# More first products ahead of the gates, sixteen gelu slots, and other quotas for one token tile's rows

## The chip, the cores and the metric

The kernel runs on one core of a Trainium2 chip. The core has a matrix engine (TensorE, PE in the profile, with its weight loads as PEld), a vector engine (VectorE, DVE), a scalar engine (ScalarE, ACT), GpSimd (POOL) and a queue for transfers (SyncE, SP). The metric is the device time of one execution in microseconds (us). Before the change three runs took 1689.63, 1690.52 and 1690.55 us, median 1690.52 us.

## The reference, cut to what matters

One layer is computed for 512 tokens of width 1024: first attention, a convolution branch and projections, then a retrieval from 16384 single-neuron experts. The change touches only the retrieval:

```python
scores = jnp.einsum('thpd,pnd->thpn', q, sub_keys)       # 8 heads, two lists of 128 keys
# top 16 of each list, top 16 of their sums: e_idx (t, 8, 16) and softmax gates (t, 8, 16)
ue = jnp.take(u_tab, e_idx, axis=0)                       # rows of 1024
a = jnp.einsum('thkd,td->thk', ue, x)
wgt = jax.nn.gelu(a) * gates
out = jnp.einsum('thk,thkd->td', wgt, jnp.take(v_tab, e_idx, axis=0))
```

The result goes through a residual sum and a layer norm.

## The kernel before, in words

Tokens are in four tiles of 128. Three tiles are computed densely over all experts, one (the own tile, TD) by gathered rows.

**The dense part.** The 16384 experts are 128 chunks of 128. The *first product* of a chunk multiplies the 128 rows of u with 384 tokens into one of two PSUM banks, in three passes (high and low parts of both sides; `three`, L1727 to L1729): 24 matmuls of 384 columns. ScalarE makes the high part of the next chunk of u (`part_u`, L891, tile whi), VectorE (in some early steps GpSimd) the low part (`low_u`, L1379, tile wlo); there are three slots of both, and ScalarE takes the gelu of the product (`gelu`, L900, tile gelz). The *second product* of a chunk has two halves of v's columns, of 9 matmuls of 512 columns each; it needs the gelu times the gates (`weigh`, L1572, tile wf, with the gates in gring), its high part (`part_w`, L944, eh) and low part (`low_w`, L1578, el), and high and low parts of v's half rows (`part_v`, L953, vhi; `low_v`, L1584, vlo). `low_v` numbers them 0 to 15 in a group. There are four slots for these parts.

**The order.** Chunks 0 to 79 (SPILL) get their first products while VectorE selects experts for the tiles, and their gelus are stored in device memory. FILL = 8 more, chunks 80 to 87, are computed with no second products beside them; `PRE` = 88. Then come 16 groups of 8 chunks. A group's *first half* does, for k = 0 to 7, first product PRE + 8g + k (as long as there is one) and half 0 of the second product of the group's k-th chunk; its *second half* does the eight halves 1. Groups 0 to 5 take chunks 80 to 127, whose gelus stay on the chip in 8 slots (PS), groups 6 to 15 take chunks 0 to 79, with their gelus loaded back. So groups 0 to 4 have first products and groups 5 to 15 have none.

**The gate wait.** The gates are laid out in device memory. SyncE loads u ahead, waits for that layout (`stage_out`, `gate_add`), then loads the first gates (`load_g(0)`) and v. VectorE's first two `weigh` stand in its order before the last of the FILL steps.

**The own tile.** 128 rows of u are gathered by GpSimd into a ring of eight slots (L675) and multiplied with the tokens by VectorE (`dot`, L1384); DOT_F gives the number in each FILL step, DOT_G in each k of the first halves of groups 0 to 4. Then 128 rows of v are gathered (L714) and added up (`own_row`, L1613 and L1616). `rows_at` gives how many a step takes: step = k in a group's first half and 8 + k in its second, and ROWS_OF the number for group 4, 5 and so on. In the last group `own_sum` and `scales` finish this tile on VectorE.

All orders are written out by hand in the code of each engine; no scheduler moves instructions.

Of the kernel before, what the change touches and what calls it, by code (L numbers as in the profile page):

```python
# [5 lines left out]
F32 = mybir.dt.float32  # L6
# [86 lines left out]
QUAD = 32  # L93


ROWS_OF = (6,) + (13,) * 8 + (12, 6)
assert sum(ROWS_OF) == SLOTS


ORDER = (1, 2, 3, 0)  # L100
STEPS = (14, 14, 26, 26)
S_AT = (0, 14, 28, 54)
FILL = 8
SPILL = sum(STEPS)
BESIDE = (CH - SPILL) // GR
PRE = SPILL + FILL
PS = 8
VR = 4
DEEP = 2 * VR


DOT_F = (0, 0, 0, 1, 1, 2, 2, 2)
DOT_G = (3, 3, 3, 3, 3, 3, 3, 3)
SEARCHING = ((0, 1, 2, 3, 4, 5, 7), (0, 1, 2, 3, 4, 5, 7), (4, 5, 7, 8), (4, 5))

LOWS = ((1, 1, 1, 1, 1, 1, 1, 1, 1, 1, 1, 1, 0, 1, 0, 1), (1, 3, 3, 2, 2, 2, 2, 1, 1, 1, 1, 1, 1, 1, 1, 3))
# [6 lines left out]

SCATTERS = ((1,) * 6 + (20,), (1, 4, 1, 48), (1, 0))
ZEROS = 16
W_GROUP = BESIDE - 2
V_GROUP = W_GROUP + 1
ROW_GROUP = NG - 4
assert len(DOT_F) == FILL and len(DOT_G) == GR
assert sum(DOT_F) + sum(DOT_G) * V_GROUP == SLOTS  # L130
assert [sum(n) for n in LOWS] == [STEPS[0], STEPS[2]]


def build(nc, x, cb, ccol, w_modn, b_modc, w_modt, wblk, b_fc, conv_wc, conv_vec, keys_t, u_t, u_tab, v_tab, rows, out):
    with ExitStack() as ctx:
# [264 lines left out]
        def v_row(i):  # L400
# [67 lines left out]
        def _(sp):  # L468
# [63 lines left out]
                sp.dma_start(gates_dram[:, z * per:(z + 1) * per, 0:P // TB, :].rearrange("p q b f -> p q (b f)"),  # L532
                             zeros[:].unsqueeze(1).broadcast_to([P, per, HALF])).then_inc(zero_out, 16)

            for c in range(PRE):
                load_u(c)
                if c == 1:
                    sp.wait_ge(zero_r, 1)
                if 0 < c <= ZEROS:
                    zero(c - 1)  # L540
                if c % 4 == 3 and 0 < c // 4 <= SPILL // 4:
                    store_gel(c // 4 - 1)
# [12 lines left out]
                sp.dma_start(gback[:, pr % 3], gel_dram[m, :, 2 * (pr % 2):2 * (pr % 2) + 2, :]  # L555
                             ).then_inc(back_in[pr % 3], 16)

            load_u(PRE)
            for i in range(2):
                sp.wait_ge(stage_out[i], 16 * (LAID * NBT // 16))  # L560
            sp.wait_ge(gate_add, 16 * SLOTS)
            load_g(0)
            for k in range(VR):
                load_v(0, k, 0)
            for c in range(PRE + 1, PRE + RAW):
                load_u(c)
            load_g(1)

# [156 lines left out]
        def _(act):  # L725
# [167 lines left out]
            def gelu(c):  # L893
                m = c // 4
                act.wait_ge(u_mm, c + 1)
                if c >= PRE:
                    act.wait_ge(w_mul, c - PRE + 1)
                elif c % 4 == 0 and m > 1:
                    act.wait_ge(gel_out[m % 2], 16 * (m // 2))
                nc.scalar.activation(gelz[:, c % PS, :], bank[c % 2][:, 0:TN], ACT.Gelu_apprx_tanh).then_inc(gel_r, 1)  # L900

            def ahead(c):

# [66 lines left out]
            def group(g, last=False):  # L970
                for k in range(GR):
                    if k == 0:
                        part_w(GR * g + GR - 1, GR - 1)
                    c = PRE + GR * g + k
                    if k and c < CH:
                        gelu(c - 1)
                    if c + 2 < CH:
                        part_u(c + 2)
                    part_v(g, k + 3, last)
                    if last and k == 6:  # L980
                        root(5, slice(TD, TT))
                if PRE + GR * g < CH:
                    gelu(PRE + GR * g + GR - 1)
                if g == W_GROUP:
                    act.wait_ge(dot_r, SLOTS)
                    nc.scalar.activation(own_a[:], own_a[:], ACT.Gelu_apprx_tanh).then_inc(own_gel, 1)
                for k in range(GR):
                    if k + 11 < 16:
                        part_v(g, k + 11, last)
                    elif not last:  # L990
                        part_v(g + 1, k - 5)
                    if k and not last:
                        part_w(GR * g + GR + k - 1, k - 1)
# [15 lines left out]
        def _(dve):  # L1009
# [549 lines left out]
            def weigh(g, k):  # L1559

                n = GR * g + k
                c, q, pr = chunk(n), n // 4, n // 2
                if g < BESIDE:
                    dve.wait_ge(gel_r, c + 1)
                    src = gelz[:, c % PS, :]
                else:
                    dve.wait_ge(back_in[pr % 3], 16 * ((pr - BESIDE * GR // 2) // 3 + 1))
                    src = gback[:, pr % 3, c % 2, :]
                dve.wait_ge(g_in[q % 2], 16 * (q // 2 + 1))
                need(dve, v_mm, 16 * g + k - 7)  # L1570
# [67 lines left out]
            def group(g, last=False):  # L1638
                for k in range(GR):
# [18 lines left out]
                    low_v(g, k + 3, last)  # L1658
                    if PRE + GR * g + k + 2 < CH:
                        low_u(PRE + GR * g + k + 2)  # L1660
                    if g < V_GROUP:
                        for _ in range(DOT_G[k]):
                            dot(next(dots))
                    else:
                        for _ in range(rows_at(g, k)):
                            own_row()
# [460 lines left out]
```

## Time and profile before

| | before |
|---|---|
| runs | 1689.63, 1690.52, 1690.55 us |
| profiled execution | 1690.79 us, its span 1689.0 us |
| PE, PEld busy | 1566.8 us (93%), 1361.4 us (81%) |
| DVE busy | 1388.3 us (82%) |
| ACT, POOL busy | 687.6 us (41%), 678.0 us (40%) |
| transfers | 422.22 MB, mean 250 GB/s |

The span is the time from the first to the last recorded instruction; the execution's own time is 1.8 us longer. The busy time of PE overstates how full it is, since neighbouring matmuls overlap in the record; its idle time, given in brackets in a timeline, is what counts. A timeline row reads: start in us, length in us, engine, line, operation, tile written and tiles read, count, and in brackets the idle time ahead of it with what ended it. The starts of two rows that follow each other on an engine tell what the first costs, since their lengths overlap a little.

### The profile page before, as it was taken

What the parts mean: (1) busy time and instruction counts of PE and PEld (TensorE: products, weight loads), DVE (VectorE), ACT (ScalarE), POOL (GpSimd) and SP (SyncE); (2) the same over time, 40 slices, a digit from 0 to 9 for tenths busy, and PEclk for the clock granted to TensorE, in tenths of its full rate; (3) what the DMA queues carried; (4) which work ended last, traced back from release to release, by engine and by line L of the source; (5) the groups of instructions that cost most, each with busy time, mean ns of one, the idle gap of its engine ahead of it and who ended that gap; (6) DMA issues with size and microseconds to landing.
All of it is one profiled execution on the core that took longest, in us unless ns stands there. A gap on an engine that the chain in (4) does not pass through costs nothing.

```text
span 1689.0 us, 22167 instructions
## 1 busy us (share of the span) xinstructions
PE 1566.8 (93%) x7772; PEld 1361.4 (81%) x7772; DVE 1388.3 (82%) x2725; ACT 687.6 (41%) x1037; POOL 678.0 (40%) x450
## 2 busy tenths in 40 slices
PE   5999999994999999999998999999988999998986
PEld 3887777773899999999997998988967777776775
DVE  5489776888489799979966987977978888887888
ACT  4335565424334345545553343343333333333342
POOL 0210000002035778677763844746643443333301
PEclk9999999997999999999999999999999999999999
DMA  8323234462676657667789989989899999999962
GB/s 350 100 76 125 88 100 162 149 205 83 229 253 206 176 159 185 180 192 183 205 229 351 395 325 339 374 310 367 285 338 366 357 382 378 362 385 384 364 223 81
DMA packets 180894, 422.22 MB, mean 250 GB/s; under 512 B 33584, under 2 KB 66480, under 8 KB 180528
## 3 DMA queue, kind: packets, MB, share of 16 engines
q1 hardware_dynamic: 90688, 264.44, 43.8%
q0 software_dynamic: 57200, 139.58, 24.9%
q10 hardware_dynamic: 32896, 16.78, 3.6%
q8 instruction: 63, 1.03, 0.2%
q14 instruction: 47, 0.39, 0.1%
HBM read 375.55 MB, written 45.15 MB: 249 GB/s over the span
## 4 chain that ended last, share of the span: by engine, by line
PE 60%; DVE 25%; issue 5%; DMA 5%; ACT 3%; SPq 0%; DVEq 0%; POOL 0%; ACTq 0%; POOLq 0%
PE bank L1727 18%; PE bank L1728 18%; PE bank L1729 18%; DVE vlo L1584 2%; DVE el L1578 2%; DVE wf L1572 2%; DVE one L1544 2%; DMA gring<-gates_by_key 2%; DVE wlo L1379 2%; DVE one L1542 2%; ACT eh L944 2%; DVE one L1546 2%; DMA gates_by_key<-stage 1%; PE bank L1873 1%; PE bank L2008 1%
## 5 line engine op out<-in xcount | busy, mean ns | idle before, releaser
L1727 PE MATMUL bank<-act_hi,whi 128*128 128x384 f32 (+1 forms) x1352 | 482.2, 357 | 12.7 <-ACT gelz L900 4.5
L1729 PE MATMUL bank<-act_hi,wlo 128*128 128x384 f32 (+1 forms) x1352 | 473.1, 350 | 0.0
L1728 PE MATMUL bank<-act_lo,whi 128*128 128x384 f32 (+1 forms) x1352 | 473.0, 350 | 0.0
L1727 PE MATMUL bank<-vhi,eh 128*128 128x512 f32 x768 | 306.7, 399 | 46.3 <-DVE vlo L1584 46.3
L1728 PE MATMUL bank<-vlo,eh 128*128 128x512 f32 x768 | 302.7, 394 | 0.0
L1729 PE MATMUL bank<-vhi,el 128*128 128x512 f32 x768 | 302.5, 394 | 0.0
L1727 PEld LDWEIGHTS bank<-act_hi,whi 128*128 128x128 f32 x1352 | 256.1, 189 | 30.9 <-issue 7.9
L1728 PEld LDWEIGHTS bank<-act_lo,whi 128*128 128x128 f32 x1352 | 256.0, 189 | 13.9
L1729 PEld LDWEIGHTS bank<-act_hi,wlo 128*128 128x128 f32 x1352 | 255.5, 189 | 13.4
L691 POOL DMA_INDIRECT gates_by_key<-selW,selS x128 | 233.6, 1825 | 70.0 <-issue 47.5
L675 POOL DMA_INDIRECT ring<-in_u_tab_dram,idxN x128 | 200.5, 1567 | 149.5 <-DVE ring L1384 98.0
L714 POOL DMA_INDIRECT ring<-in_v_tab_dram,idxN x128 | 151.2, 1182 | 231.6 <-DVE acc L1616 221.6
L1727 PEld LDWEIGHTS bank<-vhi,eh 128*128 128x128 f32 x768 | 145.9, 190 | 89.7 <-DVE vlo L1584 60.7
L953 ACT ACTIVATE vhi<-vraw 128x512 fp32r<-128x512 f32 x256 | 155.8, 623 | 138.6 <-PE bank L1729 130.3
L1584 DVE TENSOR_TENSOR vlo<-vraw,vhi 128x512 fp32r<-128x512 f32 x256 | 176.3, 696 | 36.2 <-ACT vhi L953 33.7
L1379 DVE TENSOR_TENSOR wlo<-raw,whi 128x1024 fp32r<-128x1024 f32 x108 | 131.9, 1222 | 59.1 <-ACT whi L891 57.2
L1729 PEld LDWEIGHTS bank<-vhi,el 128*128 128x128 f32 x768 | 146.0, 190 | 31.4
L1728 PEld LDWEIGHTS bank<-vlo,eh 128*128 128x128 f32 x768 | 146.1, 190 | 29.0 <-issue 0.5
L900 ACT ACTIVATE gelz<-bank 128x384 f32<-128x384 f32 x128 | 63.3, 494 | 260.2 <-PE bank L1729 247.1
L1616 DVE SCALAR_TENSOR_TENSOR acc<-ring,own_a,acc 128x1024 f32<-128x1024 f32 x127 | 162.6, 1280 | 0.0
L944 ACT ACTIVATE eh<-wf 128x384 fp32r<-128x384 f32 x128 | 67.2, 525 | 231.9 <-DVE wf L1572 229.4
L1384 DVE SCALAR_TENSOR_TENSOR ring<-ring,x2s 128x1024 f32<-128x1024 f32 x128 | 150.7, 1221 | 7.9 <-DMA ring<-in_u_tab_dram,idxN 6.6
(237 smaller groups left out, 1978.4 us busy)
## 6 DMA issues: line engine op xcount, KB each, us to landing
raw<-in_u_t_dram SPq DMA_DIRECT2D x128, 512.0 KB
vraw<-in_v_tab_dram SPq DMA_DIRECT2D x256, 256.0 KB
raw<-in_wblk_dram SPq DMA_DIRECT2D x61, 512.0 KB, 4.2
gring<-gates_by_key SPq DMA_DIRECT2D x32, 768.0 KB
raw<-in_w_modt_dram SPq DMA_DIRECT2D x32, 512.0 KB, 3.4
gates_by_key<-stage ACTq DMA_DIRECT2D x8, 2048.0 KB
gelu_ahead<-gelz SPq DMA_DIRECT2D x20, 768.0 KB
gback<-gelu_ahead SPq DMA_DIRECT2D x40, 384.0 KB
```

The lines of the kernel that those rows point to most:

```text
L675: pool.indirect_dma_start(out=ring[:, j % RING, :], out_offset=None, in_=u_tab, in_offset=bass.IndirectOffsetOnAxis(ap=idxN[:, j:j + 1], a ...
L691: pool.indirect_dma_start(out=gates_flat, out_offset=bass.IndirectOffsetOnAxis(ap=selS[:, n:n + 1], axis=0), in_=selW[:, n:n + 1], in_offs ...
L714: pool.indirect_dma_start(out=ring[:, j % RING, :], out_offset=None, in_=v_tab, in_offset=bass.IndirectOffsetOnAxis(ap=idxN[:, j:j + 1], a ...
L944: nc.scalar.activation(eh[:, k, :], wf[:, k % 2, :], ACT.Copy).then_inc(w_hi, 1)
L953: nc.scalar.activation(hi_slot, row, ACT.Copy).then_inc(v_hi, 1)
L1379: nc.vector.tensor_tensor(wlo[:, c % SPL, :], raw[:, c % RAW, :], whi[:, c % SPL, :].bitcast(F32), ALU.subtract).then_inc(u_lo, 1)
L1384: nc.vector.scalar_tensor_tensor(out=ring[:, j % RING, :], in0=ring[:, j % RING, :], scalar=1.0, in1=x2s[:], op0=ALU.mult, op1=ALU.mult, a ...
L1584: nc.vector.tensor_tensor(lo_slot, v_row(2 * GR * g + n)[0], hi_slot.bitcast(F32), ALU.subtract).then_inc(v_lo, 1)
L1616: nc.vector.scalar_tensor_tensor(out=acc[:, TD, :], in0=ring[:, j % RING, :], scalar=own_a[:, j:j + 1], in1=acc[:, TD, :], op0=ALU.mult, o ...
L1727: mm(o, wh, mh, start=start, stop=False)
L1728: mm(o, wh, ml, start=False, stop=False)
L1729: return mm(o, wl, mh, start=False, stop=stop)
```

## The change

Gelu results from chunk 80 on have 16 slots: the 8 of gelz and 8 more in gelz2, which lies on memory of the selection, so that the gelu of chunk 88 waits for the end of the selection, and those from chunk 96 on for `w_mul`. FILL is 12, so `PRE` is 92: groups 0 to 3 have eight first products, group 4 has four. SyncE issues 91 loads of u (0 to 90) ahead of the wait for the gates, where it issued 89 (0 to 88), which is one less counted against PRE. The dots are 12 in the FILL steps, 27 in each of groups 0 to 3 and 8 in group 4 (before 8, and 24 in each of five groups). Rows of v are 4 in group 4, 12 in groups 5 to 14 and 4 in group 15 (before 6, then 13 in groups 5 to 12, 12 in group 13, 6 in group 14). The gelu of the own tile's dots moves on ScalarE from the end of group 4's first half to its step 5.

```diff
-ROWS_OF = (6,) + (13,) * 8 + (12, 6)
+ROWS_OF = (4,) + (12,) * 10 + (4,)
-FILL = 8
+FILL = 12
+GS = 16
-DOT_F = (0, 0, 0, 1, 1, 2, 2, 2)
-DOT_G = (3, 3, 3, 3, 3, 3, 3, 3)
+DOT_F = (0, 0, 0, 1, 1, 1, 1, 1, 1, 2, 2, 2)
+DOT_G = (4, 3, 3, 4, 3, 3, 4, 3)
+DOT_W = (2, 2, 2, 2, 0, 0, 0, 0)
-W_GROUP = BESIDE - 2
+W_GROUP = (CH - PRE) // GR
+        gelz2 = sb("gelz2", [P, GS - PS, TN], F32, 184)
+        def gel_slot(c):
+            slot = c % PS if c < SPILL else (c - SPILL) % GS
+            return gelz[:, slot, :] if slot < PS else gelz2[:, slot - PS, :]
 # SyncE
-            for c in range(PRE):
+            for c in range(PRE - 1):
                 load_u(c)
...
-            load_u(PRE)
             for i in range(2):
                 sp.wait_ge(stage_out[i], 16 * (LAID * NBT // 16))
             sp.wait_ge(gate_add, 16 * SLOTS)
             load_g(0)
             for k in range(VR):
                 load_v(0, k, 0)
-            for c in range(PRE + 1, PRE + RAW):
+            for c in range(PRE - 1, PRE + RAW):
                 load_u(c)
             load_g(1)
 # ScalarE, gelu(c)
-                if c >= PRE:
-                    act.wait_ge(w_mul, c - PRE + 1)
-                elif c % 4 == 0 and m > 1:
+                if c >= SPILL + GS:
+                    act.wait_ge(w_mul, c - SPILL - GS + 1)
+                elif c == SPILL + PS:
+                    act.wait_ge(sel_r, TT)
+                elif c < SPILL + PS and c % 4 == 0 and m > 1:
 # ScalarE, group(g)
+                    if g == W_GROUP and k == 5:
+                        act.wait_ge(dot_r, SLOTS)
+                        nc.scalar.activation(own_a[:], own_a[:], ACT.Gelu_apprx_tanh).then_inc(own_gel, 1)
 # VectorE, group(g)
-                    if g < V_GROUP:
-                        for _ in range(DOT_G[k]):
+                    if g <= W_GROUP:
+                        for _ in range((DOT_G if g < W_GROUP else DOT_W)[k]):
```

VectorE at the gate wait, before: the end of the eight FILL steps, with the low parts of u, the dots, and the first two `weigh` (wf).

```order
L1379 TENSOR_TENSOR wlo<-raw,whi 128x1024
L1384 SCALAR_TENSOR_TENSOR ring,own_a<-ring,x2s 128x1024 x2
L1379 TENSOR_TENSOR wlo<-raw,whi 128x1024
L1384 SCALAR_TENSOR_TENSOR ring,own_a<-ring,x2s 128x1024 x2
L1572 TENSOR_TENSOR wf<-gelz,gring 128x384 x2
L1584 TENSOR_TENSOR vlo<-vraw,vhi 128x512
L1578 TENSOR_TENSOR el<-wf,eh 128x384 x2
L1379 TENSOR_TENSOR wlo<-raw,whi 128x1024
```

The same place with the change:

```order
L1388 TENSOR_TENSOR wlo<-raw,whi 128x1024
L1393 SCALAR_TENSOR_TENSOR ring,own_a<-ring,x2s 128x1024
L1388 TENSOR_TENSOR wlo<-raw,whi 128x1024
L1393 SCALAR_TENSOR_TENSOR ring,own_a<-ring,x2s 128x1024 x2
L1388 TENSOR_TENSOR wlo<-raw,whi 128x1024
L1393 SCALAR_TENSOR_TENSOR ring,own_a<-ring,x2s 128x1024 x2
L1581 TENSOR_TENSOR wf<-gelz,gring 128x384 x2
L1593 TENSOR_TENSOR vlo<-vraw,vhi 128x512
L1587 TENSOR_TENSOR el<-wf,eh 128x384 x2
L1388 TENSOR_TENSOR wlo<-raw,whi 128x1024
```

Four more low parts of u and four more dots stand ahead of the first `weigh`; what follows it up to the low part of the chunk two ahead is the same list.

VectorE at the start of group 8's second half, before (13 rows in the group). The first row shown here is the own row of step 7, vlo is a low part of v, acc an own row.

```order
L1616 SCALAR_TENSOR_TENSOR acc<-ring,own_a,acc 128x1024
L1584 TENSOR_TENSOR vlo<-vraw,vhi 128x512
L1616 SCALAR_TENSOR_TENSOR acc<-ring,own_a,acc 128x1024
L1584 TENSOR_TENSOR vlo<-vraw_111,vhi 128x512
L1572 TENSOR_TENSOR wf<-gback,gring 128x384
L1578 TENSOR_TENSOR el<-wf,eh 128x384
L1616 SCALAR_TENSOR_TENSOR acc<-ring,own_a,acc 128x1024
L1584 TENSOR_TENSOR vlo<-vraw_111,vhi 128x512
L1572 TENSOR_TENSOR wf<-gback,gring 128x384
L1578 TENSOR_TENSOR el<-wf,eh 128x384
L1584 TENSOR_TENSOR vlo<-vraw_111,vhi 128x512
```

With the change (12 rows in the group), from the own row of step 7 on:

```order
L1625 SCALAR_TENSOR_TENSOR acc<-ring,own_a,acc 128x1024
L1593 TENSOR_TENSOR vlo<-vraw,vhi 128x512
L1593 TENSOR_TENSOR vlo<-vraw_112,vhi 128x512
L1581 TENSOR_TENSOR wf<-gback,gring 128x384
L1587 TENSOR_TENSOR el<-wf,eh 128x384
L1625 SCALAR_TENSOR_TENSOR acc<-ring,own_a,acc 128x1024
L1593 TENSOR_TENSOR vlo<-vraw_112,vhi 128x512
L1581 TENSOR_TENSOR wf<-gback,gring 128x384
L1587 TENSOR_TENSOR el<-wf,eh 128x384
L1625 SCALAR_TENSOR_TENSOR acc<-ring,own_a,acc 128x1024
L1593 TENSOR_TENSOR vlo<-vraw_112,vhi 128x512
```

The own row between the first two low parts (step 8) is gone, and one stands in step 10, where none stood.

VectorE at the start of the last group, before; the rows on xfin and stats are `own_sum`:

```order
L1572 TENSOR_TENSOR wf<-gback,gring 128x384
L1578 TENSOR_TENSOR el<-wf,eh 128x384
L1584 TENSOR_TENSOR vlo<-vraw,vhi 128x512
L1584 TENSOR_TENSOR vlo<-vraw_111,vhi 128x512 x3
L1633 TENSOR_TENSOR acc<-acc,rows_114 128x512
L1634 SCALAR_TENSOR_TENSOR xfin<-xfin,acc 128x512
L1035 BN_STATS stats<-xfin 128x6
L1584 TENSOR_TENSOR vlo<-vraw_111,vhi 128x512
```

With the change:

```order
L1593 TENSOR_TENSOR vlo<-vraw,vhi 128x512
L1625 SCALAR_TENSOR_TENSOR acc<-ring,own_a,acc 128x1024
L1593 TENSOR_TENSOR vlo<-vraw_112,vhi 128x512
L1625 SCALAR_TENSOR_TENSOR acc<-ring,own_a,acc 128x1024
L1593 TENSOR_TENSOR vlo<-vraw_112,vhi 128x512
L1625 SCALAR_TENSOR_TENSOR acc<-ring,own_a,acc 128x1024
L1593 TENSOR_TENSOR vlo<-vraw_112,vhi 128x512
L1625 SCALAR_TENSOR_TENSOR acc<-ring,own_a,acc 128x1024
L1642 TENSOR_TENSOR acc<-acc,rows_115 128x512
L1643 SCALAR_TENSOR_TENSOR xfin<-xfin,acc 128x512
L1044 BN_STATS stats<-xfin 128x6
L1593 TENSOR_TENSOR vlo<-vraw_112,vhi 128x512
```

Four own rows stand among the first low parts of v, ahead of `own_sum`.

## Rows read from the trace of the kernel before

**Rows 1.** Busy time by stage: engine columns with counts, granted clock, DMA share, GB/s.
```profile
904.80:927.40 22.60, 14.36 (x66) 13.25 (x66) 16.61 (x29) 10.71 (x20) 7.28 (x6) 0.91 0.93 371
1055.00:1121.00 66.00, 66.00 (x336) 60.14 (x335) 55.43 (x88) 24.32 (x40) 39.04 (x24) 1.00 0.93 342
1340.60:1378.40 37.80, 33.64 (x144) 26.72 (x144) 33.51 (x46) 13.18 (x25) 15.61 (x13) 1.00 1.00 378
1493.50:1538.00 44.50, 36.74 (x144) 29.12 (x144) 33.82 (x47) 13.49 (x26) 16.28 (x14) 0.92 1.02 395
1575.80:1613.60 37.80, 33.56 (x144) 26.72 (x144) 32.32 (x45) 13.21 (x25) 12.04 (x10) 1.00 1.00 369
1613.60:1645.30 31.70, 30.99 (x136) 25.64 (x137) 25.56 (x39) 13.29 (x25) 0.00 (x0) 1.00 0.59 185
```

**Rows 2.** Timeline of PE: start, length, engine, line, tiles, idle before and releaser.
```profile
909.30 0.41 PE L1727 MATMUL bank<-act_hi,whi 128*128 128x384 f32 x1 [4.51 <-ACT gelz L900]
...
927.41 0.69 PE L1727 MATMUL bank<-act_hi,whi 128*128 128x384 f32 x1 [3.75 <-DVE wlo L1379]
...
1260.32 2.72 PE L1933 MATMUL bank<-dg,consts 128*128 128x512 f32 x4 [3.08 <-DVE dg L1243]
```

**Rows 3.** Timeline of DVE at the gate wait.
```profile
897.98 1.23 DVE L1379 TENSOR_TENSOR wlo<-raw,whi 128x1024 fp32r<-128x1024 f32 x1 [0.65 <-ACT whi L891]
...
906.66 1.02 DVE L1572 TENSOR_TENSOR wf<-gelz,gring 128x384 f32<-128x384 f32 x2
...
911.28 1.22 DVE L1384 SCALAR_TENSOR_TENSOR ring<-ring,x2s 128x1024 f32<-128x1024 f32 x1
...
912.43 1.22 DVE L1384 SCALAR_TENSOR_TENSOR ring<-ring,x2s 128x1024 f32<-128x1024 f32 x1
...
926.14 1.22 DVE L1379 TENSOR_TENSOR wlo<-raw,whi 128x1024 fp32r<-128x1024 f32 x1
```

**Rows 4.** Timeline of ACT at the gate wait and inside group 2.
```profile
892.35 0.49 ACT L900 ACTIVATE gelz<-bank 128x384 f32<-128x384 f32 x1 [2.72 <-PE bank L1729]
...
896.50 0.49 ACT L900 ACTIVATE gelz<-bank 128x384 f32<-128x384 f32 x1 [2.72 <-PE bank L1729]
896.89 1.05 ACT L891 ACTIVATE whi<-raw 128x1024 fp32r<-128x1024 f32 x1
...
1066.09 0.49 ACT L900 ACTIVATE gelz<-bank 128x384 f32<-128x384 f32 x1 [3.49 <-PE bank L1729]
...
1072.36 0.49 ACT L900 ACTIVATE gelz<-bank 128x384 f32<-128x384 f32 x1 [3.49 <-PE bank L1729]
```

**Rows 5.** Chain that ended last, around the gate wait: start, length, what.
```profile
869.61 24.00 DMA gates_by_key<-stage
...
896.16 9.33 DMA ring<-in_u_tab_dram,idxN
```

**Rows 6.** Timeline of DVE in the groups without first products.
```profile
1345.41 1.28 DVE L1616 SCALAR_TENSOR_TENSOR acc<-ring,own_a,acc 128x1024 f32<-128x1024 f32 x1
1346.61 0.69 DVE L1584 TENSOR_TENSOR vlo<-vraw,vhi 128x512 fp32r<-128x512 f32 x1
...
1354.67 0.69 DVE L1584 TENSOR_TENSOR vlo<-vraw,vhi 128x512 fp32r<-128x512 f32 x1 [0.15 <-ACT vhi L953]
...
1378.44 1.29 DVE L1584 TENSOR_TENSOR vlo<-vraw,vhi 128x512 fp32r<-128x512 f32 x2
...
1523.45 0.69 DVE L1584 TENSOR_TENSOR vlo<-vraw,vhi 128x512 fp32r<-128x512 f32 x1 [3.22 <-ACT vhi L953]
...
1527.32 0.56 DVE L1572 TENSOR_TENSOR wf<-gback,gring 128x384 f32<-128x384 f32 x1 [3.18 <-DMA gring<-gates_by_key]
...
1648.05 0.69 DVE L1584 TENSOR_TENSOR vlo<-vraw,vhi 128x512 fp32r<-128x512 f32 x1 [0.86 <-ACT vhi L953]
```

**Rows 7.** Timeline of POOL in group 2, first and last row gather of 24.
```profile
1058.20 1.67 POOL L675 DMA_INDIRECT ring<-in_u_tab_dram,idxN  x1 [20.41 <-DVE ring L1384]
...
1103.29 0.96 POOL L675 DMA_INDIRECT ring<-in_u_tab_dram,idxN  x1 [0.30 <-issue]
```

More of the change, by code:

```diff
@@ L129 @@
 assert len(DOT_F) == FILL and len(DOT_G) == GR
-assert sum(DOT_F) + sum(DOT_G) * V_GROUP == SLOTS
+assert sum(DOT_F) + sum(DOT_G) * W_GROUP + sum(DOT_W) == SLOTS
 assert [sum(n) for n in LOWS] == [STEPS[0], STEPS[2]]
@@ L895, in gelu @@
                 act.wait_ge(u_mm, c + 1)
-                if c >= PRE:
-                    act.wait_ge(w_mul, c - PRE + 1)
-                elif c % 4 == 0 and m > 1:
+                if c >= SPILL + GS:
[3 more added lines that the diff above has]
+                elif c < SPILL + PS and c % 4 == 0 and m > 1:
                     act.wait_ge(gel_out[m % 2], 16 * (m // 2))
-                nc.scalar.activation(gelz[:, c % PS, :], bank[c % 2][:, 0:TN], ACT.Gelu_apprx_tanh).then_inc(gel_r, 1)
+                nc.scalar.activation(gel_slot(c), bank[c % 2][:, 0:TN], ACT.Gelu_apprx_tanh).then_inc(gel_r, 1)
             def ahead(c):
@@ L974, in group @@
                     c = PRE + GR * g + k
-                    if k and c < CH:
+                    if k and c - 1 < CH:
                         gelu(c - 1)
@@ L981, in group @@
                         root(5, slice(TD, TT))
-                if PRE + GR * g < CH:
+                    if g == W_GROUP and k == 5:
+                        act.wait_ge(dot_r, SLOTS)
+                        nc.scalar.activation(own_a[:], own_a[:], ACT.Gelu_apprx_tanh).then_inc(own_gel, 1)
+                if PRE + GR * g + GR - 1 < CH:
                     gelu(PRE + GR * g + GR - 1)
-                if g == W_GROUP:
-                    act.wait_ge(dot_r, SLOTS)
-                    nc.scalar.activation(own_a[:], own_a[:], ACT.Gelu_apprx_tanh).then_inc(own_gel, 1)
                 for k in range(GR):
@@ L1564, in weigh @@
                     dve.wait_ge(gel_r, c + 1)
-                    src = gelz[:, c % PS, :]
+                    src = gel_slot(c)
                 else:
```

## The prediction

> **What bounds the kernel now.** I read the stages first (busy time by stage), then the idle times of PE in its timeline, then for each of them the engine that ended it. While groups 1 to 4 run, PE is busy without a break: the stage from 1055 to 1121 us shows 66.00 of 66.00 us [rows 1]. Before and behind that there are two kinds of holes. At the gate wait PE stands 4.51 us and then 3.75 us, first for a gelu, then for a low part of u [rows 2]. From group 5 on PE waits for VectorE in every group: 33.64 us of PE lie in 37.80 us [rows 1]. The tail is VectorE's. So a gain has to come from a hole of PE at the gates, or from VectorE's chain in the late groups. What lies elsewhere is covered by PE.
>
> I measure late groups by a mark, the start of VectorE's low part 3 of a group; the last four stretches of [rows 1] run from mark to mark.
>
> **Part 1, four more first products at the gates.** One first product takes 896.50 - 892.35 = 4.15 us, one with half a second product behind it 1072.36 - 1066.09 = 6.27 us [rows 4]. Before, PE ends product 87 at 909.30 - 4.51 = 904.8 and then stands, since ScalarE sits in front of the gelu that frees the bank, waiting for VectorE's first `weigh` at 906.66 [rows 2, 3]. That one was late because the layout's last write took 24.00 us, and a gather behind it 9.33 us more, to about 905.5 [rows 5].
>
> With the change the first `weigh` stands four low parts later in VectorE's order, so PE's own pace sets it, the gates being long there. It follows product 89, which ends at 904.8 + 2 x 4.15 = 913.1. Behind that come the gelu (896.89 - 896.50 = 0.39), the high part (897.98 - 896.89 = 1.09) [rows 3, 4], the low part and two dots, three times 1.15 (912.43 - 911.28) [rows 3]: 4.9 us. The first `weigh` starts at 918.0. From it VectorE and ScalarE pass the same list as before to the low part two chunks ahead, which ends at 926.14 + 1.22 = 927.4, that is 20.7 us after 906.66 [rows 3]. With the change this is at 938.7. PE wants it at 904.8 + 4 x 4.15 + 2 x 6.27 = 933.9. So the first hole goes and the second grows from 3.75 to about 4.8 us. Before, PE resumed at 927.4; now it resumes 11.3 us later with 16.6 us more work done: **-5.3 us**. This includes the slow clock between the holes (granted 0.91 from 904.8 to 927.4 [rows 1]). Its ends are -8 (the second hole closes too, or the clock holds) and -2 (a load of u or of the second gates, which SyncE issues only behind the low part of chunk 91, lands late).
>
> **Part 2, one load fewer ahead of the wait.** Loads 89 and 90 now go ahead of the gates and share their bandwidth: 1 MB, at most 2.8 us at the 371 GB/s of that stretch [rows 1]. VectorE's pace leaves 918.0 - 906.7 = 11.3 us, so nothing.
>
> **Part 3, 27 dots in groups 0 to 3.** Three more at 1.15 us are 3.4 us of VectorE per group. In group 2's stage it is busy 55.4 of 66.0 us [rows 1]. PE covers it: nothing. GpSimd gives the gathers in (1103.29 - 1058.20) / 23 = 1.96 us each [rows 7]; 27 take 52.9 us of a group's 66.5. Their 1.57 MB lift 342 GB/s [rows 1] to 366, and 395 is seen elsewhere [rows 1].
>
> **Part 4, group 4.** Its own rows fall from 6 to 4, all in the stretch in which VectorE is behind PE: the hole in front of the diagonals' matmuls is 3.08 us [rows 2]. An own row costs 1346.61 - 1345.41 = 1.20 us [rows 6]: **-2.4 us**. Fewer first products and dots there move PE's time into part 1 and cost nothing.
>
> **Part 5, groups 5 to 12, 13 rows to 12.** The cycle is closed by two pieces. VectorE catches up with PE at low part 12 (at 1354.67, with 0.15 us of idle ahead), and from there its list runs 23.8 us to the next mark at 1378.44 [rows 6]; then PE is followed again. Only own rows in the steps from 9 on lengthen it. A quota of 13 puts a row in step 8 and six in 9 to 15; a quota of 12 puts none in step 8 and six in 9 to 15. The row that goes stood where PE sets the pace. The trace has the proof: group 13 had 12 rows already and took 37.80 us from mark to mark, as a group with 13 did (37.80 us) [rows 1]. So **0** for eight groups, where a plain count would say -8 x 1.20 = -9.6.
>
> One stretch is disturbed: 44.50 us in place of 37.80 [rows 1], with VectorE idle 3.22 us for v and 3.18 us for the gates [rows 6] at 395 GB/s, when the last stage's inputs are loaded too. A row fewer is 0.52 MB, 1.4 us of transfer at 378 GB/s [rows 1]; two groups' worth is 2.8. I take **-2** of the 6.7 us, with ends 0 and -6.7.
>
> **Part 6, groups 14 and 15.** Group 14 goes from 6 rows in steps 0 to 5 to 12 rows, thus to the full cycle: 37.8 in place of 31.7 us [rows 1], **+6.1**. Group 15 gets four rows ahead of `own_sum`: 4 x 1.20 = 4.8 us, less the 0.86 us that VectorE idled there for PE [rows 6]: **+3.9**, since from there to the end VectorE's list is the tail. Ends: +6 (PE hides the last four) and +11.
>
> **The sum**: -5.3 - 2.4 - 2 + 6.1 + 3.9 = +0.3 us on the profiled span of 1689.0. The execution took 1690.79 and the median of the runs is 1690.52, 0.3 lower, so I predict **1691 us**: no change within what a measurement tells apart, 0.2% or 3.4 us.
>
> **Rivals.**
> - *The transfers relax wholly* (faster). The stall of 6.7 us in the disturbed stretch disappears instead of shrinking: 1691 - 4.7 = 1686 us. For it: the share of the DMA engines is 1.00 to 1.02 there [rows 1], so even a row fewer may leave buffers full. Against it: the burst of about 3 MB of final inputs stays. Chance 0.21.
> - *Row quotas gain as counted, or the tail is hidden* (faster). If own rows cost their time wherever they stand, groups 5 to 12 give -9.6, the end +12: no better. But if PE covers the ten added rows at the end, -10 and 1681 us. Against it: VectorE is busy 25.56 of 31.70 us in group 14 [rows 1] and its chain of six rows costs 7.2. Chance 0.09.
> - *The gathers and the bandwidth bind in groups 0 to 3* (slower). This decides as soon as the 24.2 MB of a group (366 GB/s x 66.0 us) take longer than the group, thus below 366 GB/s. At the 342 GB/s of that stage as a ceiling they take 70.7 us: 4 x 4.2 = +17, 1708 us; at 360 GB/s 67.2, +3, 1694 us. For it: dots and low parts of u share one list on VectorE, so a late gather delays PE's next weights. Against it: in the first halves GpSimd issues without pause already [rows 7], so the three more are pushed into the second halves, where its engine waited 20.41 us [rows 7]. Chance 0.17 of a loss over 3.4 us.
> - *Deeper stall at the gates* (slower): a late load of u after the gates costs part 1 its gain, +5: 1696 us. Chance 0.07.
> - The forecast itself: 0.46.
>
> The Trainium skill speaks for the third rival: its page "DMA: Bandwidth & Descriptors", section "Where 436 GB/s comes from", says that for transfers between device memory and SBUF the memory side binds, at about 358 GB/s per core. By it, as an estimate from that page, a group would need 24.2 / 358 = 67.6 us, and four groups would lose some 4 us (1695 us). This case's trace does not agree: 378 and 395 GB/s are measured [rows 1].
>
> **Range and chances.** The forecast's own range is 1688 to 1694. Taking in the first rival, the late load and the mild form of the third gives 1684 to 1697. Faster by over 0.2% 0.30, within 0.2% 0.46, slower 0.24.
>
> **What would show it.** Right: one hole of PE of about 5 us near 934, none near 905, and the first `weigh` near 918; the hole before the diagonals near 1 us; marks 37.8 us apart in groups 6 to 12 and also from 14 to 15; `own_sum` starting some 7.2 us after the last mark (four low parts and four rows, 4 x 1.8). Wrong: marks closer than 37.8 us with 12 rows; idle time of PE inside groups 0 to 3; a disturbed stretch that is gone; no hole at all at the gates.

## The result, and the profile after

The changed kernel takes 1700.67 us (1699.34 to 1701.98, four runs) beside 1690.53 us of the kernel before on the same chip: a ratio of 1.006, 95% interval 1.0042 to 1.0077. It is slower by 0.6%. The forecast was 1691 us, and its range ended at 1697. The profiled execution took 1699.34 us, its span is 1697.5 us, 8.5 above the 1689.0 of before.

At the gate wait PE now stands twice, 0.54 us and 4.60 us, where [rows 2] have 4.51 and 3.75. Timeline of PE after (start, length, engine, line, tiles, idle ahead with what ended it):

```profile
928.45 0.41 PE L1736 MATMUL bank<-act_hi,whi 128*128 128x384 f32 x1 [0.54 <-ACT gelz L909]
939.53 0.45 PE L1736 MATMUL bank<-act_hi,whi 128*128 128x384 f32 x1 [4.60 <-DVE wlo L1388]
986.54 0.50 PE L1736 MATMUL bank<-vhi,eh 128*128 128x512 f32 x1 [1.47 <-DVE vlo L1593]
1054.92 0.50 PE L1736 MATMUL bank<-vhi,eh 128*128 128x512 f32 x1 [1.63 <-DVE vlo L1593]
1122.74 0.50 PE L1736 MATMUL bank<-vhi,eh 128*128 128x512 f32 x1 [1.07 <-DVE vlo L1593]
1191.14 0.50 PE L1736 MATMUL bank<-vhi,eh 128*128 128x512 f32 x1 [1.65 <-DVE vlo L1593]
1260.52 3.56 PE L1942 MATMUL bank<-dg,consts 128*128 128x512 f32 x4 [3.06 <-DVE dg L1252]
```

A *hole* is a stretch in which PE stands idle. The four holes from 986 to 1191 are new. The prediction named "idle time of PE inside groups 0 to 3" as the sign that would make it wrong. In the kernel before PE has no hole of more than 0.35 us from 927.41 until 1251.49.

Busy time by stage after, columns as in [rows 1]. The first row is one period of the groups with dots, between two of ScalarE's high parts of v that are one group apart; the others run from the end of PE's third hole in a group to the end of the third in the next:

```profile
1063.28:1131.03 67.75, 66.68 (x337) 60.37 (x336) 58.96 (x94) 24.75 (x41) 40.32 (x27) 1.00 0.93 354
1380.52:1418.32 37.80, 33.58 (x145) 26.71 (x145) 32.31 (x45) 13.21 (x25) 14.22 (x12) 1.00 0.98 360
1493.94:1538.01 44.07, 36.41 (x145) 28.61 (x145) 32.48 (x45) 13.32 (x25) 14.40 (x12) 0.92 1.01 380
1613.63:1651.57 37.94, 33.62 (x145) 26.72 (x145) 32.39 (x45) 13.31 (x25) 9.83 (x8) 1.00 0.79 286
```

Before, between the same marks (one group with dots, one with own rows):

```profile
1044.27:1110.72 66.45, 66.45 (x338) 60.50 (x337) 55.47 (x88) 24.85 (x41) 39.04 (x24) 1.00 0.92 340
...
1341.35:1379.18 37.83, 33.64 (x144) 26.72 (x144) 33.54 (x46) 13.21 (x25) 15.61 (x13) 1.00 1.00 377
```

So where did 8.5 us go? Reading both traces from mark to mark:

| stretch | predicted | measured | how it is read |
|---|---|---|---|
| gate wait | -5.3 | -4.5 | PE resumes at 939.53 in place of 927.41, with 16.6 us more work done |
| groups 0 to 3 | 0 | +7.0 | high parts 12 at 981.09, 1049.31, 1117.69, 1185.51, 1237.02; before at 968.70, 1035.15, 1101.61, 1168.06, 1234.51 |
| group 4 | -2.4 | -2.3 | high part 12 of group 4 to the diagonals' matmuls 23.5 in place of 25.8 |
| groups 5 to 13, undisturbed | 0 | -0.5 | 37.8 a group with 12 rows, 37.8 with 13 |
| disturbed stretch | -2 | -0.3 | 44.07 in place of 44.40 |
| groups 14 and 15 | +10.0 | +9.2 | third hole of group 13 to the end of the span: 83.87 in place of 74.7 |

These add to +8.6, against 8.5 on the spans. In the second line a group took 66.45 us before and takes 68.2, 68.4 and 67.8 now; the high part of group 0 is 0.3 us later than the gates explain, and the last distance, 51.5 us, is 1.65 more than the old one less the four first products (4 x 4.15) that went to the gates: 0.3 + 1.8 + 1.9 + 1.4 + 1.65 = 7.0. That term is 7.0 of the 8.2 us between the forecast +0.3 and the measured +8.5.

**What happens in groups 0 to 3.** Timeline of DVE before, group 2's first half: the low parts of v at which VectorE waits for ScalarE, that is, stands ahead of PE.

```profile
1081.43 0.69 DVE L1584 TENSOR_TENSOR vlo<-vraw,vhi 128x512 fp32r<-128x512 f32 x1 [0.51 <-ACT vhi L953]
...
1087.98 0.69 DVE L1584 TENSOR_TENSOR vlo<-vraw,vhi 128x512 fp32r<-128x512 f32 x1 [1.01 <-ACT vhi L953]
...
1093.97 0.69 DVE L1584 TENSOR_TENSOR vlo<-vraw,vhi 128x512 fp32r<-128x512 f32 x1 [0.73 <-ACT vhi L953]
...
1100.23 0.69 DVE L1584 TENSOR_TENSOR vlo<-vraw,vhi 128x512 fp32r<-128x512 f32 x1 [1.00 <-ACT vhi L953]
1102.27 0.69 DVE L1584 TENSOR_TENSOR vlo<-vraw,vhi 128x512 fp32r<-128x512 f32 x1 [1.35 <-ACT vhi L953]
```

These are 4.6 us, and they come late: at the four low parts before 1081 VectorE doesn't wait, it is catching up. Most of the rest of its idle time in the group is a 0.59 us wait in each `weigh`, between wf and el, and lies in the second half. Three dots more are 3 x 1.15 = 3.4 us, and with 27 dots the ring of gathered rows runs empty more often. After, the waits of DVE in one period, 994.85 to 1063.28 (what waited for what, us in total, times, longest):

```profile
DVE el L1587 <- ACT eh L953: 4.7, 8, 0.6
DVE ring L1393 <- DMA ring<-in_u_tab_dram,idxN: 1.9, 4, 1.0
DVE wf L1581 <- DMA gring<-gates_by_key: 1.6, 1, 1.6
DVE vlo L1593 <- ACT vhi L962: 0.9, 1, 0.9
```

Before, in the same period (977.85 to 1044.27), leaving out the waits of el:

```profile
DVE vlo L1584 <- ACT vhi L953: 3.7, 5, 1.3
DVE wf L1572 <- DMA gring<-gates_by_key: 1.5, 1, 1.5
DVE ring L1384 <- DMA ring<-in_u_tab_dram,idxN: 0.9, 2, 0.8
```

The slack of 3.7 has shrunk to 0.9. Group 2 of after, from low part 3, where VectorE last stands ahead of PE, over the three dots that wait longest for a gathered row, to low part 10, and behind three more dots low parts 11 and 12 together:

```profile
1074.88 0.69 DVE L1593 TENSOR_TENSOR vlo<-vraw,vhi 128x512 fp32r<-128x512 f32 x1 [0.91 <-ACT vhi L962]
...
1108.00 1.23 DVE L1393 SCALAR_TENSOR_TENSOR ring<-ring,x2s 128x1024 f32<-128x1024 f32 x1 [0.53 <-DMA ring<-in_u_tab_dram,idxN]
...
1113.80 1.23 DVE L1393 SCALAR_TENSOR_TENSOR ring<-ring,x2s 128x1024 f32<-128x1024 f32 x1 [0.37 <-DMA ring<-in_u_tab_dram,idxN]
...
1115.67 1.23 DVE L1393 SCALAR_TENSOR_TENSOR ring<-ring,x2s 128x1024 f32<-128x1024 f32 x1 [0.64 <-DMA ring<-in_u_tab_dram,idxN]
...
1116.82 0.69 DVE L1593 TENSOR_TENSOR vlo<-vraw,vhi 128x512 fp32r<-128x512 f32 x1
...
1121.99 1.29 DVE L1593 TENSOR_TENSOR vlo<-vraw,vhi 128x512 fp32r<-128x512 f32 x2
```

PE waits 1.07 us for low part 11. From low part 3 to low part 11 VectorE needs more time than PE leaves it, and it starts the second half behind. That time has two pieces. In groups 1, 2 and 3 of the changed kernel it is 47.64, 47.11 and 47.64 us; the waits for gathered rows are 2.2, 1.7 and 2.2 of them, and the instructions 45.4 to 45.5 (41.8 in the kernel before, with 24 dots). Less PE's hole behind it (1.63, 1.07, 1.65) the stretch is 46.0 us in all three groups. So, as an estimate from these rows, PE lets 46.0 us pass: the 27 dots alone would just fit, and with the waits for rows they don't. The trace suggests why rows come late: VectorE asks for 27 of them in these 47 us, and GpSimd issues its 27 gathers over the same time, one right after the other (0.30 us of idle between two):

```profile
1078.12 1.68 POOL L682 DMA_INDIRECT ring<-in_u_tab_dram,idxN  x1 [21.20 <-DVE ring L1393]
...
1125.05 1.32 POOL L682 DMA_INDIRECT ring<-in_u_tab_dram,idxN  x1 [0.30 <-issue]
```

Whether 27 gathers are more than a whole group can carry, or only more than its first half can, this trace alone doesn't tell: that was the first question for the experiments.

### The profile page after: what moved, and what is told of

It reads as the page before. It is cut to its first block, busy times and chain, and to the rows that moved or that the text cites. A ratio compares the mean times of both kernels' runs of the same rounds, so it can differ in the third digit from the quotient of the medians.

```text
span 1697.5 us, 22160 instructions
## 1 busy us (share of the span) xinstructions
PE 1567.8 (92%) x7772; PEld 1358.3 (80%) x7772; DVE 1387.9 (82%) x2725; ACT 686.6 (40%) x1037; POOL 661.2 (39%) x450
## 3 DMA queue, kind: packets, MB, share of 16 engines
q8 instruction: 63, 1.03, 0.2%
## 4 chain that ended last, share of the span: by engine, by line
PE 42%; DVE 30%; DMA 9%; issue 8%; POOL 6%; ACT 4%; SPq 0%; DVEq 0%; ACTq 0%; POOLq 0%
PE bank L1736 12%; PE bank L1737 12%; PE bank L1738 12%; POOL ring L682 6%; DVE wf L1581 3%; DVE vlo L1593 3%; DMA ring<-in_u_tab_dram,idxN 3%; DVE el L1587 3%; ACT eh L953 3%; DVE wlo L1388 3%; DMA gring<-gates_by_key 3%; DVE one L1553 2%; DVE one L1551 2%; DVE one L1555 2%; DMA gates_by_key<-stage 2%
## 5 line engine op out<-in xcount | busy, mean ns | idle before, releaser
L721 POOL DMA_INDIRECT ring<-in_v_tab_dram,idxN x128 | 154.7, 1208 | 287.5 <-DVE acc L1625 240.5
L682 POOL DMA_INDIRECT ring<-in_u_tab_dram,idxN x128 | 180.0, 1406 | 136.9 <-DVE ring L1393 86.8
```

The source lines that it names most:

```text
L682: pool.indirect_dma_start(out=ring[:, j % RING, :], out_offset=None, in_=u_tab, in_offset=bass.IndirectOffsetOnAxis(ap=idxN[:, j:j + 1], a ...
L721: pool.indirect_dma_start(out=ring[:, j % RING, :], out_offset=None, in_=v_tab, in_offset=bass.IndirectOffsetOnAxis(ap=idxN[:, j:j + 1], a ...
```

## The experiments

Each was run beside the kernel before on the same chip, whose medians in the three sets were 1691.27 us (1 to 4), 1689.3 us (5 to 8) and 1689.42 us (9 to 12).

**1. Dots undone** (groups 0 to 3 at 24 dots, and the other twelve in group 4):

```diff
-DOT_G = (4, 3, 3, 4, 3, 3, 4, 3)
-DOT_W = (2, 2, 2, 2, 0, 0, 0, 0)
+DOT_G = (3, 3, 3, 3, 3, 3, 3, 3)
+DOT_W = (4, 4, 4, 4, 4, 0, 0, 0)
```

> The changed kernel with 24 dots in each of groups 0 to 3 and 20 in group 4 (in place of 27 and 8). Theory (the three more dots per group are what made groups 0 to 3 longer, 1.7 us each): the four groups are again 66.5 us from one low part 12 to the next, PE has no hole in them, and the time is about 6.8 us under the changed kernel, so some 3 us over the kernel before. Rival (the loss comes from the longer stay at the gates, whatever the dots): the groups stay at 68.2 us and the time is that of the changed kernel, 10 us over the kernel before.

Measured: 1700.59 us (1695.0 to 1702.4), ratio 1.0063 [1.0039, 1.0087]. By the time alone the theory would be dead. The trace says otherwise (it is of the fastest of the five runs, 1695.0 us, so only its stages are used here). ScalarE's high parts one group apart stand at 989.82, 1056.27, 1122.72 and 1189.18: 66.45 us, and PE has no hole. The gain was lost again in group 4, whose first half has only four first products, so that 20 dots have less work of PE beside them; VectorE also waits 2.8 us for gathered rows there. Timeline of PE in this kernel:

```profile
1226.32 0.50 PE L1736 MATMUL bank<-vhi,eh 128*128 128x512 f32 x1 [0.89 <-DVE vlo L1593]
1231.50 0.50 PE L1736 MATMUL bank<-vhi,eh 128*128 128x512 f32 x1 [2.85 <-DVE vlo L1593]
...
1260.87 3.59 PE L1942 MATMUL bank<-dg,consts 128*128 128x512 f32 x4 [3.08 <-DVE dg L1252]
```

The diagonals' matmuls start at 1260.87 as they did at 1260.52. This undoing was no clean one: it moved the load, it didn't remove it.

**2. Rows undone:**

```diff
-ROWS_OF = (4,) + (12,) * 10 + (4,)
+ROWS_OF = (6,) + (13,) * 8 + (12, 6)
```

> The changed kernel with the own rows of the kernel before (6, eight times 13, 12, 6). Theory (the ten rows moved to groups 14 and 15 cost 9.2 us there, the two taken from group 4 give 2.3, the eight taken from groups 5 to 12 give nothing): about 7 us under the changed kernel, 3 us over the kernel before. Rival (the quotas of groups 5 to 12 do relieve the transfers and are worth their count, 9.6 us, so that the move is neutral): the time of the changed kernel.

Measured: 1689.43 us (1688.98 to 1692.73), ratio 0.9998 [0.9985, 1.0011], 11.2 us under the changed kernel. By these medians that is what the new quotas cost, and 9.2 us of it stand at the end: from the third hole of group 13 to the end of the span 1687.8 - 1613.14 = 74.7 us here, 83.9 in the changed kernel. What the gates gain (4.5) and the dots lose (7.0) should have left +2.5 against the kernel before; it came out nearer 0. In the profile the diagonals' matmuls are 1.4 us later than before, but from there to the end of group 5's last hole are 39.49 us at a granted clock of 1.00, where the kernel before took 41.64 at 0.96. So in this profile the clock, and not the change, gave back at least a part.

**3. Both undone.**

> Both undone, so that only the four more first products, the sixteen gelu slots and the load order are left of the change. Theory: the gate part by itself is a gain of 4.5 us, so 1686 us, and the two losses add up without touching each other. Rival (the larger second hole at the gates and the two more loads ahead of the gates eat it): no difference from the kernel before, 1690 us.

Measured: 1694.25 us (1692.16 to 1698.49), ratio 1.002 [1.0006, 1.0034]. The theory's 1686 was wrong for the same reason as in experiment 1: groups 0 to 3 are again 66.45 us apart, and PE has holes of 0.61 and 3.43 us in group 4's first half.

**4. The kernel before with the new row quotas only.**

> The kernel before with only the new row quotas. Theory: 9.2 lost in groups 14 and 15, 2.3 gained in group 4, nothing in groups 5 to 12: 7 us over the kernel before, 1697 us. Rival (the rows are harmless, and the whole loss is from the dots): 1690 us.

Measured: 1694.37 us (1690.83 to 1697.69), ratio 1.0027 [1.0014, 1.0041]: +3.1 by the medians and +2.4 to +6.9 by the interval, where 7 were expected: a miss. The profiled span of 1695.9 us is 6.9 above the 1689.0 of before, but the profiled execution, 1697.69 us, was the slowest of the ten, and it has one slow cycle of 1.6 us more than before (last section). Stage by stage it shows what was expected: the diagonals' matmuls start 2.4 us earlier (1257.95). The third hole of group 13 ends at 1612.02, and from there to the end are 83.9 us, as in the changed kernel. What made the median smaller isn't known.

**5. The same 27 dots and gathers, three dots in the second half.** Every count stays as it is, only the place of three dots changes:

```diff
-DOT_G = (4, 3, 3, 4, 3, 3, 4, 3)
+DOT_G = (3, 3, 3, 3, 3, 3, 3, 3)
+DOT_S = (0, 1, 0, 1, 0, 1, 0, 0)
...
+                    if g < W_GROUP:
+                        for _ in range(DOT_S[k]):
+                            dot(next(dots))
```

> The changed kernel with the same 27 dots and 27 gathers in each of groups 0 to 3, but three of the dots moved from the first half of the group into its second half. Theory A (in the first halves VectorE's list of 27 dots is longer than PE's work; its idle time of the second halves cannot be used there): groups 0 to 3 come back to 66.5 us apart from 68.1, holes of PE near 986, 1055, 1123 and 1191 gone, -6.8 us against the changed kernel's 1700.7, so 1694. Theory B (27 gathers a group are too much for GpSimd or for the transfers): the groups stay at 68 us, about 1700.

Measured: 1690.92 us (1688.4 to 1692.38), 9.8 us under the changed kernel; against before 1.0009 [0.9994, 1.0025]. Stages of this kernel, two groups from mark to mark:

```profile
990.96:1057.41 66.45, 66.45 (x337) 60.51 (x336) 58.63 (x94) 24.85 (x42) 39.10 (x27) 1.00 0.96 368
1057.41:1123.86 66.45, 66.45 (x337) 60.51 (x336) 58.45 (x94) 24.85 (x41) 39.93 (x27) 1.00 0.95 364
```

27 gathers a group, 368 GB/s, and PE without a hole: neither GpSimd's pace over a whole group nor the transfers bind. VectorE is busy 58.5 us as in the changed kernel (59.0); only the place differs. From PE's return at the gates to high part 12 of group 4 are 290.45 us here and 297.49 in the changed kernel, 7.0 less, where the theory said 6.8. The median fell by more, in part since PE returned 1.4 us earlier in this profile (938.12).

So the three dots in the first half are the cause. The experiment took two things out of that half together, though: the instructions of three dots (41.7 to 41.8 us from low part 3 to low part 11, in place of 45.4 to 45.5 in groups 1 to 3) and a part of the waits for gathered rows (1.0 to 1.6 us in place of 1.7 to 2.2). Which of them costs how much was not tested apart; no run has 27 dots in the first half and no wait for rows.

**6. One own row moved from step 11 to step 8:**

```diff
-                return (step + 1) * n // (2 * GR) - step * n // (2 * GR)
+                return 0 if step in (0, 4, 11, 12) else 1
```

> The changed kernel with the same 12 own rows a group, but one of them moved from step 11 to step 8, so that five instead of six stand in steps 9 to 15. Theory A (VectorE's list from low part 12 to the next low part 3 closes the cycle, and VectorE stands 1.34 us ahead of low part 12): groups 5 to 13 take 36.6 us instead of 37.8, -10.8 us, so about 1690. Theory B (the transfers already hold these groups: share of the DMA engines 0.98, 362 GB/s): less than 0.5 us per group, 1697 to 1700.

Measured: 1691.95 us (1691.43 to 1695.14), 8.7 us under the changed kernel. Stages from the end of a group's last hole to that of the next (the third of them is a slow cycle, clock 0.96; last section):

```profile
1300.33:1337.01 36.68, 33.57 (x144) 26.80 (x144) 32.40 (x45) 13.22 (x25) 14.49 (x12) 1.00 1.01 384
1337.01:1373.68 36.67, 33.55 (x144) 26.80 (x145) 32.38 (x45) 13.22 (x25) 14.48 (x12) 1.00 0.99 371
1373.68:1411.96 38.28, 35.16 (x144) 27.93 (x144) 32.70 (x45) 13.21 (x25) 14.59 (x12) 0.96 0.97 356
```

With the same number of rows the cycle falls from 37.80 to 36.67 us. Theory A had said 36.6. So part 5 of the prediction is shown from both sides: a row less in step 8 is worth nothing (the changed kernel), a row less behind low part 12 is worth 1.13 us.

**7. No own rows in the last group:**

```diff
-ROWS_OF = (4,) + (12,) * 10 + (4,)
+ROWS_OF = (4,) + (13,) * 4 + (12,) * 6
```

> The changed kernel with no own rows in the last group: 13 instead of 12 in groups 5 to 8, and the last twelve in steps 0 to 11 of group 14. Theory A (my sixth step: each row in the last group costs 1.2 us of tail, and groups 5 to 8 with a row more keep their 37.8 us): -3.9 us in the last group and about -2 in group 14, whose steps 9 to 15 hold three rows, so 1695. Theory B (PE hides the tail rows, or the thirteenth row costs its own 1.2 us in groups 5 to 8): 1699 to 1703.

Measured: 1693.84 us (1689.32 to 1697.89), 6.8 us under the changed kernel. In the trace group 14 takes 37.24 us (1612.48 to 1649.72), 0.7 less where 2 were expected, and from there to the end of the span 42.0 us in place of 45.9: **-3.9**, the predicted term. Groups 5 to 8 with 13 rows keep 37.8.

**8. Own rows put into VectorE's wait for ScalarE.** Between wf and el of every `weigh` VectorE stands 0.59 us for the high part eh:

```diff
                         weigh(g + 1, k - 1)
+                        if g > W_GROUP:
+                            for _ in range(rows_at(g, GR + k)):
+                                own_row()
                         if k < GR - 1:
                             low_w(g + 1, k - 1)
...
-                    if g >= W_GROUP and not last:
+                    if g >= W_GROUP and not last and (g == W_GROUP or k == 0):
```

> The changed kernel with the own rows of steps 9 to 15 in groups 5 to 14 put between a chunk's product with the gates (wf) and its low part (el), where VectorE waits 0.59 us for ScalarE's high part. Theory A (VectorE's list with those 0.59 us sets the cycle): five to six times 0.59 us less in each group, 34.5 to 35.0 us a cycle where nothing else binds, nine groups, about -27 us: 1673. Theory B (the transfers bind, at most about 380 GB/s for 13.7 MB a group): a cycle of 36.0 us, -16 us: 1684. Theory C (they bind already at 362 GB/s): no gain, 1700.

Measured: 1663.32 us (1662.82 to 1666.37), ratio 0.9864 [0.9836, 0.9892] to before and 37 us under the changed kernel, 10 more than theory A said. Timeline of DVE in this kernel: with a row between wf and el nothing waits there any more (of the eight waits of 0.59 us in a cycle two are left, where no row stands). Then its stages:

```profile
1344.65 0.55 DVE L1581 TENSOR_TENSOR wf<-gback,gring 128x384 f32<-128x384 f32 x1
1345.12 1.28 DVE L1625 SCALAR_TENSOR_TENSOR acc<-ring,own_a,acc 128x1024 f32<-128x1024 f32 x1
1346.31 0.55 DVE L1587 TENSOR_TENSOR el<-wf,eh 128x384 fp32r<-128x384 f32 x1
```

```profile
1330.74:1365.14 34.40, 32.93 (x144) 26.95 (x144) 32.03 (x45) 13.55 (x25) 16.42 (x12) 1.00 1.03 401
1365.14:1399.54 34.40, 32.93 (x144) 26.95 (x144) 31.97 (x45) 13.59 (x25) 16.66 (x12) 1.00 1.03 402
```

The cycle is 34.40 us, PE's three holes have become one of 1.47 us, and the transfers go at 402 GB/s: theories B and C fall. The 36.5 us between the two spans (1697.5, 1661.0) can be read off: -0.7 up to the diagonals' matmuls (1260.52, 1259.82), -4.7 from there to the end of group 5's last hole (1301.71, 1296.34), which the theory had not counted, and -31.1 over the nine cycles to 1651.57 and 1615.07: eight times 3.4, 0.7 in the disturbed stretch, and 3.2 for two slow cycles (last section) that this profile doesn't have. The end is the same, 45.9 us.

**9. Experiments 5 and 8 together** (the rows of group 4 are put into the wait too).

> The changed kernel with three of the 27 dots in the second halves of groups 0 to 3, and with the own rows of groups 4 to 14 put where VectorE waits for ScalarE's high part of a weight. Theory (both losses are VectorE's list, in different stretches, so they add): 1663.3 - 7 for groups 0 to 3, - 1 to 2 for the four rows of group 4: 1655. Rival (when groups 0 to 3 end earlier, the transfers at 402 GB/s are late instead): 1660 or more, with waits for v or rows in groups 5 to 13.

Measured: 1654.37 us (1653.34 to 1654.41), ratio 0.9796 [0.978, 0.9812]: the gains add. It is the fastest version, 2.0% under the kernel before.

**10. The same without own rows in the last group.**

> As the one before, and with no own rows in the last group (13 instead of 12 in groups 5 to 8, twelve in steps 0 to 11 of group 14). Theory: four rows less of tail, 4 x 1.2 less 0.9 of wait = -3.9, and groups 5 to 8 keep 34.4 us since the thirteenth row stands in step 8 or earlier: 1651. Rival (the thirteenth row fills the last idle time ahead of low part 12, or its 0.52 MB are too much at 402 GB/s): 0.5 to 1.2 us per group given back, 1653 to 1656.

Measured: 1656.4 us (1654.92 to 1658.36), no gain where 3 us were expected. The tail did get shorter (42.0 us from the last third hole to the end, in place of 45.9), but the groups with 13 rows did not keep 34.4:

```profile
1288.77:1324.23 35.46, 33.24 (x144) 26.87 (x144) 33.07 (x46) 13.43 (x24) 19.09 (x13) 1.00 1.03 402
1324.23:1360.25 36.02, 34.55 (x145) 28.09 (x145) 33.38 (x46) 13.43 (x24) 17.68 (x13) 0.95 1.03 402
1360.25:1394.90 34.65, 32.93 (x145) 26.95 (x145) 33.05 (x46) 13.44 (x24) 19.07 (x13) 1.00 1.03 402
```

All three move 402 GB/s at a share of 1.03, as with 12 rows; the rival was right in that the thirteenth row now has a price. The 36.02 us are not all of it, since the granted clock was 0.95 there (a slow cycle costs 1.6 us, last section); the cycles at full clock are 1.1 and 0.3 us above 34.4. Whether it is the bytes or VectorE's list is not separated: both are nearly full.

**11. The kernel before with the own rows in the wait, nothing else.**

> The kernel before, with its own rows of steps 9 to 15 put where VectorE waits for ScalarE's high part of a weight, nothing else. Theory: groups 5 to 12 with 13 rows come to about 34.4 us from 37.8, since the thirteenth row stands ahead of low part 12 as in the kernel before: nine groups x -3.4 = -30, 1660. Rival (13 rows are 14.1 MB, at 402 GB/s 35.1 us): 1666.

Measured: 1664.97 us (1663.23 to 1665.47), ratio 0.9862 [0.9845, 0.9878]. The rival's 1666 fits, not the theory's 1660: with 13 rows the cycles are 35.2, 36.0 (at a clock of 0.95), 34.4, 34.8 and 36.2 us.

**12. The gate part alone** (experiment 5 with the old row quotas).

> The gate part alone: the changed kernel with three of the 27 dots in the second halves of groups 0 to 3 (so that they cost nothing there) and the row quotas of the kernel before. Theory (my first step, measured -4.5 on the trace, and nothing else left): 1690.5 - 4.5 = 1686. Rival (what is gained at the gates is given back behind them): the same as before, 1690.

Measured: 1685.01 us (1681.25 to 1688.9), ratio 0.9976 [0.9965, 0.9987], -4.4 us against the 1689.42 beside it. The gain of part 1 is real, and is not given back behind the gates. Experiment 2 has the same quotas and all 27 dots in the first half. Taken by the ratios, the place of the three dots is worth 3.7 us between these two, and 8.6 us between the changed kernel and experiment 5. The traces agree better: the stretch of 290.45 us named in experiment 5 is 290.45 us here too, and 297.41 in experiment 2, so 7.0 us both times.

## Why the prediction was wrong, step by step

- **Part 1, the gates: right.** The second hole of 4.60 us (forecast 4.8) ends at 939.53 (forecast 938.7), the first `weigh` stood near 918.8 (forecast 918.0), and -4.5 us came of it where -5.3 was forecast; experiment 12 gives -4.4. A small hole of 0.54 us stayed, which the forecast didn't have.
- **Part 2, one load fewer: right.** VectorE's low part, not a load, ends the hole, near where it was forecast. (Its heading counts wrong: 91 loads with PRE at 92, where there were 89 with PRE at 88, are two fewer than before, counted against PRE.)
- **Part 3, 27 dots: wrong, and the cause of the miss.** It said "PE covers it: nothing", from VectorE's 55.4 busy us of 66.0 in a group. That is a sum over two halves. The dots stand only in the first half, where VectorE's usable slack was 4.6 us in group 2, while 66.0 - 55.4 = 10.6 us of idle were counted. Three dots take 3.4 of the 4.6, so the right slack alone would still have said "covered", if barely; the step also left out that 27 dots in that half make VectorE wait 1.7 to 2.2 us for gathered rows in groups 1 to 3, where it waited 0.2 to 0.9 in the kernel before. Measured: +7.0 us over four groups, shown by experiment 5, in which the same work with three dots in the other half costs nothing. The third rival had the place and the size (1694 to 1708). Its ceiling of bandwidth is refuted: 368 GB/s flow with no hole in experiment 5. Its other sentence, that a late gather delays PE's next weights by way of VectorE's list, is part of what happened, and how large a part stays open. Experiment 8 reached 402. The Trainium skill, "DMA: Bandwidth & Descriptors", section "Where 436 GB/s comes from", has the memory side bind at about 358 GB/s; neither trace agrees.
- **Part 4, group 4: right in size**, -2.3 for -2.4, but not in place. The hole before the diagonals was to shrink to 1 us and stands at 3.06 as before (3.08); what went are the two holes ahead of it, 0.75 and 1.08 us at 1251.49 and 1254.90. What the step passed over showed only in experiments 1 and 3: that fewer dots there was worth something. Twelve dots moved back into that half give back what four groups save.
- **Part 5, the quota of 12: right for the eight groups, too high for the disturbed stretch.** 37.8 us with 12 as with 13 rows, and experiment 6 shows the reason. The relief of the disturbed stretch was put at -2 and came to -0.3: VectorE waits 2.1 us for v and 4.0 us for the gates there, where it was 3.2 and 3.2. The wait was passed from one input to the other. That is 1.7 us of the miss.
- **Part 6, the end: right**, +9.2 for +10.0. Timeline of DVE after at the end of group 14: the last mark, the last of the four own rows, and `own_sum` 7.3 us behind the mark (forecast 7.2):

```profile
1650.82 0.69 DVE L1593 TENSOR_TENSOR vlo<-vraw,vhi 128x512 fp32r<-128x512 f32 x1
...
1656.83 1.28 DVE L1625 SCALAR_TENSOR_TENSOR acc<-ring,own_a,acc 128x1024 f32<-128x1024 f32 x1
1658.14 0.69 DVE L1642 TENSOR_TENSOR acc<-acc,rows 128x512 f32<-128x512 f32 x1
```

Five of six steps held in the main, with errors of 0.1 to 1.7 us that partly cancel; the sum of +0.3 lacked the one that was set to zero without a bound from above. Had the slack been read in the half where the dots stand, as it was for the own rows in part 5, it would have been 4.6 us against 3.4 of new work, too close to be called nothing. A bound from above of 4 x 3.4 = 14 us would have taken the range past the result.

## What to carry to other kernels

Compare added work with the idle time of the stretch in which it stands, and only with that idle time that lies behind a wait for the engine that sets the pace: busy shares over a loop's whole period hide both. When a stretch is nearly full, ask also whether its inputs still come in time: here the gathered rows did not. Short fixed waits between two engines (0.59 us here, at every step) look useless, but an independent instruction put into one takes that much off its price; here that was worth 24 us in the kernel before and 37 in the changed one, more than any quota. And an undoing that moves work elsewhere has to be read in the trace, stage by stage: by its time alone experiment 1 would have refuted a theory that the trace bears out.

## What was not expected of the hardware

Some cycles of the late groups take 39.4 us in place of 37.8, in most of the profiles, at different groups. In the changed kernel this is one of them, cut into four, of which the first two are shown:

```profile
1301.71:1311.00 9.29, 9.29 (x34) 7.55 (x35) 8.34 (x10) 2.68 (x5) 3.84 (x4) 0.82 1.04 396
1311.00:1321.00 10.00, 10.00 (x46) 8.29 (x45) 7.76 (x11) 2.95 (x5) 4.38 (x4) 1.00 1.01 398
```

The granted clock is 0.82 in the first quarter, so part of it ran at 1.2 GHz in place of 2.4, just behind PE's three holes. The same holes are in every group, yet most cycles keep 1.00; what picks the cycle isn't settled. Each costs 1.6 us. The profiles hold two of them (before, changed), none (experiment 1) or three (experiment 4), which can make a part of the spread of the runs of one kernel (1685.09 to 1694.46 us for the kernel before in one set). The clock fell behind a single hole too: in experiment 8 PE stood 1.81 us ahead of 1053.13, the granted clock of the next 10 us was 0.83, and that group took 70.15 us in place of 66.45. A difference of 2 or 3 us between two profiled spans should first be searched for such cycles.

The transfers reached 402 GB/s at a busy share of the DMA engines of 1.03 for a group of own rows. The 378 GB/s that I had taken for close to full in [rows 1] was only what the kernel asked for.
